# Ordering two weight streams in a decoder layer: output tiles behind the modulation ring, and fewer bytes loaded

## The chip, the cores and the metric

The kernel runs on the 8 cores of one Trainium2 chip. The cores exchange nothing; each computes 32 of the 256 tokens of the output and loads all the weights it needs itself. The metric is the device time of one execution in microseconds (us), on the slowest core.

## What is computed

```python
cs  = silu(c)                                       # c [1, 2048]
shift1, scale1, gate1, shift2, scale2, gate2 = cs @ w_ada + b_ada        # w_ada [2048, 6 * 2048]
h   = rmsnorm(x, g_pre_mix) * (1 + scale1) + shift1                      # x [256, 2048]
q_lat, kv_lat, k_rope, mq, mk, mv = split(h @ w_in)                      # 768, 512, 64, 1024, 1024, 1024
o_mla  = 8 heads on rmsnorm(q_lat) @ w_uq and rmsnorm(kv_lat) @ w_ukv, causal, rotary part of 64
o_moba = 8 heads on mq, mk, mv, causal, with a distance penalty (one block of 256 keys)
o   = concat(rmsnorm(o_mla), rmsnorm(o_moba))
x   = x + gate1 * rmsnorm(o @ w_out, g_post_mix)
h2  = rmsnorm(x, g_pre_ffn) * (1 + scale2) + shift2
q   = h2 @ w_peer_q; per head: top 16 of 128 keys in each half, top 16 of their 256 sums -> ids, gates
y2  = sum over 8 * 16 experts: (gelu(h2 . u_experts[id]) * gate) * v_experts[id]
out = x + gate2 * rmsnorm(y2, g_post_ffn)
```

All inputs are float32. Each core needs the keys and values of all 256 tokens, but the queries, the residual and everything after attention of its own 32 tokens alone.

## The kernel before

Weights come in two streams, each through four buffers of 16 KB a partition.

- `wring`, requested by SyncE (SP) in the order of `STREAM`: 8 tiles `p1` (latent and keys, 1600 KB each), 16 tiles `p2` (values and queries, 1408 KB), 3 `uq` (1536 KB), `uk`, `uv`, 8 `out`, 8 `pq` (2048 KB each), `sub` (1024 KB), 5 `gate2` (2048 KB). A tile is requested when TensorE has used the one four places earlier (`w_used`), and SP waits for that in order.
- `ring`, requested by GpSimd (POOL): 40 tiles `w_ada` of 2048 KB and then the first 3 of `gate2`, each requested when VectorE has used the one four places earlier (`ada_used`). Tiles 0 to 15 hold shift1 and scale1 in four quarters, 16 to 23 gate1, 24 to 31 shift2, 32 to 39 scale2. VectorE multiplies each by `cs` and adds it to `acc` (`ada(lo, hi)`, L784 and L787); TensorE sums `acc` over the partitions (`mod_sum`, and `mod_wide` for the last three).

Each engine has one program, written out in order; engines meet at semaphores. VectorE's order is the one the change touches: it uses ring tiles up to `ADA_AT[0]` = 20, waits for the latent's sum of squares (`kv_mm`, which TensorE gives after the ninth `p2` tile), normalises the latent, and uses further tiles at the places that `ADA_AT` names: to 23 after the latent, to 25 ahead of the rotary part, to 27 after the second softmax, to 36 after attention (`o_ok`, L879; ahead of these tiles it prepares `sel`, `csb` and `mixw`), to 38 after `x1`, to 40 after the norm of `x1`. `h2` needs all 40 and the output product, and `pq` needs `h2`. `sub` needs `pq`; the routing on VectorE (L912 to L958) gives the expert indices, and then POOL gathers 32 rows' tiles of `u_experts` and 32 of `v_experts` of 1 MB each into the buffers of `ring`. The eight `gate2` tiles are used by TensorE after `sub` (L600).

TensorE's `own_product` multiplies 32 rows by a weight tile of two chunks in 16 matmuls; the `p2` loop (L376, L382) does 16 matmuls a tile; `repeated` (L536) brings a row of `wide` to all tokens in 8 matmuls.

Every core loads `x` feature by feature with its own 32 tokens appended (`x_all`, 288 columns a chunk, `TA`), its own rows once more (`x_own` into `x1`), and a table `cst` of 2352 columns: the identity, the rotary exchange, a summing pattern, three masks with their distance penalties, cosines and sines, and a picking pattern. For the products with the gathered experts `h2` is split into three bf16 parts `hb` on 128 rows (4 column blocks of 32 tokens); they have to become `hbw`, 96 rows (3 parts of 32 tokens) of 2048. ScalarE does it by one transfer to DRAM (L732) and three back (L735), issued between 497.9 and 502.7 us; TensorE reads `hbw` from L583 on.

Of the kernel before, what the change touches and what calls it, by code (L numbers as in the profile page):

```python
# [99 lines left out]

def tables(core):

    t = np.zeros((P, C_ALL), np.float32)
# [9 lines left out]
    q = core * OWN + np.arange(OWN)[:, None]
    k = np.arange(T)[None, :]
    past = k <= q
    t[:, C_BIAS:C_BIAS + T] = np.tile(np.where(past, np.float32(0), np.float32(BIG)), (HS, 1))
    for h in range(MH):
        g, j = h // HS, h % HS
        slope = np.float32(2.0 ** (-(h + 1.0)))
        t[j * OWN:(j + 1) * OWN, C_BIAS + (1 + g) * T:C_BIAS + (2 + g) * T] = np.where(  # L120
            past, slope * (k - q).astype(np.float32), np.float32(BIG))
    inv = (np.float32(10000.0) ** (-np.arange(half, dtype=np.float32) / np.float32(half))).astype(np.float32)
    ang = (np.arange(T, dtype=np.float32)[:, None] * inv[None, :]).astype(np.float32)
    own = ang[core * OWN:(core + 1) * OWN]
    for off, f in ((C_COS, np.cos), (C_SIN, np.sin)):
        t[0:ROPE, off:off + T] = np.tile(f(own).T.astype(np.float32), (2, MH))
        t[0:ROPE, off + T:off + 2 * T] = np.tile(f(ang).T.astype(np.float32), (2, 1))
# [929 lines left out]
```

## Time and profile before

| | us |
|---|---|
| median of 3 runs | 776.99 (771.27 to 778.71) |
| the profiled execution | 772.34 |
| its span on the slowest core (core 4) | 770.5 |
| spans of the 8 cores | 763.6 to 770.5 |
| busy: TensorE matmuls, VectorE, ScalarE, GpSimd | 442.3, 315.6, 67.9, 83.4 |
| TensorE starts `p1`; `p2`; the `out` product; `pq` | 63.3; 204.0; 360.8; 494.7 |
| last `pq` tile's product ends; first gather issued; last `gate2` product ends | 535.7; 557.3; 571.3 |

The span runs from the first to the last instruction of the core. A view of stretches gives the mean rate of the core's DMA engines (GB/s) in each; MB and GB are powers of ten, KB is 1024 bytes, so that a tile of 2048 KB is 2.10 MB.

### The profile page before, as it was taken

To read this page: it belongs to the slowest core of one execution; us is meant where nothing else is said; L and a number is where in the kernel's file an instruction comes from. 1 tells how busy PE (TensorE), PEld (TensorE's weight loads), DVE (VectorE), ACT (ScalarE), POOL (GpSimd) and SP (SyncE) were. 2 spreads that over 40 slices of the span, in tenths; PEclk is the share of its full clock that TensorE was granted. 3 is DMA by queue.
4 is the path that set the end of the run, shared out by engine and by line. 5 is a ranking of instruction groups with operands and counts; after the bars stand their busy time and mean duration, and the time that the engine had idled before them with its cause. 6 is when DMAs were issued, how large, how long until landed. Compare 5 with 4: busy or idle time off the path is not lost.

```text
span 770.5 us, 4733 instructions; the slowest of 8 cores (763.6 to 770.5 us)
## 1 busy us (share of the span) xinstructions
PE 442.3 (57%) x1920; PEld 182.4 (24%) x1920; DVE 315.6 (41%) x375; ACT 67.9 (9%) x154; POOL 83.4 (11%) x111
## 2 busy tenths in 40 slices
PE   0508639967969986676322600535755555555664
PEld 0407437756523422152000100101110000110010
DVE  0673467456200531557542534400824334333333
ACT  1101010101200003021000100100010000100001
POOL 1000000000000000000000000000042222332210
PEclk9957859998988997796756555567876565655555
DMA  8999999999999899999999999899999999999995
GB/s 252 337 328 338 331 344 338 336 332 338 339 338 319 287 299 337 346 339 346 342 346 336 351 342 342 282 305 336 344 339 343 340 334 336 340 340 337 327 345 191
DMA packets 24083, 252.75 MB, mean 328 GB/s; under 512 B 2807, under 2 KB 3191, under 8 KB 3575
## 3 DMA queue, kind: packets, MB, share of 16 engines
q0 software_dynamic: 15408, 157.29, 59.5%
q1 hardware_dynamic: 8064, 94.32, 37.1%
q10 hardware_dynamic: 590, 0.84, 0.4%
q8 instruction: 15, 0.25, 0.1%
q14 instruction: 6, 0.05, 0.0%
HBM read 251.79 MB, written 0.66 MB: 328 GB/s over the span
## 4 chain that ended last, share of the span: by engine, by line
DMA 69%; PE 17%; DVE 9%; issue 2%; ACT 2%; POOL 1%; ACTq 0%; POOLq 0%; DVEq 0%
DMA ring<-w_ada 34%; DMA rows<-v_experts,idx 23%; DMA wring<-w_p 6%; PE ps L376 5%; DVE acc L787 5%; DMA wring<-w_pq 4%; DMA wring<-w_uk 3%; PE ps L617 2%; PE ps L363 2%; PE ps L528 2%; PE ps L382 1%; PE ps L358 1%; POOL rows L303 1%; PE ps L502 1%; DVE acc L784 1%
## 5 line engine op out<-in xcount | busy, mean ns | idle before, releaser
L787 DVE SCALAR_TENSOR_TENSOR acc<-ring,small,acc 128x1024 f32<-128x1024 f32 (+1 forms) x105 | 182.8, 1741 | 111.6 <-DMA ring<-w_ada 108.5
L969 DVE SCALAR_TENSOR_TENSOR dump<-rows,ps 128x1024 f32<-128x1024 f32 x64 | 75.6, 1219 | 127.5 <-DMA rows<-u_experts,idx 127.5
L617 PE MATMUL ps<-rows,mixw 128*32 128x512 f32 x256 | 58.1, 997 | 81.9 <-DMA rows<-v_experts,idx 81.9
L376 PE MATMUL ps<-wring,hT 128*128 128x512 f32 x128 | 64.9, 653 | 13.6 <-DMA wring<-w_p 12.8
L300 POOL DMA_DIRECT2D ring<-w_ada x40 | 21.8, 547 | 419.6 <-DVE acc L787 418.8
L363 PE MATMUL ps<-hT,wring 128*128 128x256 f32 x256 | 59.6, 386 | 0.0
L583 PE MATMUL ps<-hbw,sel 96*128 96x512 bf16 x128 | 57.1, 598 | 0.0
L528 PE MATMUL ps<-wring,oT 128*32 128x512 f32 x128 | 25.3, 939 | 45.8 <-DMA wring<-w_out 45.8
L363 PEld LDWEIGHTS ps<-hT,wring 128*128 128x128 f32 x256 | 47.3, 190 | 12.3 <-issue 6.5
L303 POOL DMA_INDIRECT rows<-u_experts,idx x32 | 29.9, 936 | 156.0 <-DVE gateT L958 78.7
L358 PE MATMUL ps<-hT,wring 128*128 128x256 f32 x128 | 35.5, 427 | 16.6 <-ACT hT L648 16.6
L376 PEld LDWEIGHTS ps<-wring,hT 128*128 128x128 f32 x128 | 25.2, 207 | 52.3 <-issue 35.1
L303 POOL DMA_INDIRECT rows<-v_experts,idx x32 | 29.8, 933 | 51.7 <-PE ps L617 50.5
L337 PE MATMUL ps<-ones,acc 128*128 128x1 f32 x64 | 10.9, 300 | 42.0 <-DVE acc L787 42.0
L528 PE MATMUL ps<-wring,h2T 128*32 128x512 f32 x128 | 23.0, 876 | 18.7 <-DMA wring<-w_pq 18.0
L358 PEld LDWEIGHTS ps<-hT,wring 128*128 128x128 f32 x128 | 27.3, 216 | 21.1 <-issue 16.8
L617 PEld LDWEIGHTS ps<-rows,mixw 128*32 128x32 f32 x256 | 6.1, 132 | 110.1 <-DMA rows<-v_experts,idx 110.1
L544 PE MATMUL ps<-acc,ones 128*32 128x512 f32 x24 | 5.8, 1061 | 44.4 <-DVE acc L787 41.7
L583 PEld LDWEIGHTS ps<-hbw,sel 96*128 96x128 bf16 x128 | 13.5, 127 | 65.8 <-issue 64.8
L771 DVE TENSOR_SCALAR rx<-ps 128x288 f32<-128x288 f32 (+1 forms) x2 | 0.9, 438 | 58.8 <-PE ps L389 58.8
L751 ACT ACTIVATE gelu<-dots 128x1 f32<-128x1 f32 x32 | 9.4, 295 | 168.5 <-DVE dump L969 168.5
L344 PE MATMUL ps<-sqx,ones 128*128 128x288 f32 x32 | 10.9, 514 | 21.3 <-ACT sqx L637 21.3
(181 smaller groups left out, 291.1 us busy)
## 6 DMA issues: line engine op xcount, KB each, us to landing
ring<-w_ada POOLq DMA_DIRECT2D x40, 2048.0 KB, 30.8
wring<-w_p SPq DMA_DIRECT2D x16, 1408.0 KB, 15.4
wring<-w_out SPq DMA_DIRECT2D x8, 2048.0 KB, 37.5
wring<-w_pq SPq DMA_DIRECT2D x8, 2048.0 KB, 36.8
wring<-w_p SPq DMA_DIRECT2D x8, 1600.0 KB, 31.1
wring<-w_gate SPq DMA_DIRECT2D x5, 2048.0 KB, 19.0
ring<-w_gate POOLq DMA_DIRECT2D x3, 2048.0 KB, 28.4
wring<-w_uq SPq DMA_DIRECT2D x3, 1536.0 KB, 28.5
```

Source lines behind the costliest of these rows:

```text
L300: pool.dma_start(ring[:, n % RING, :], src).then_inc(ada_full[n % RING], 16)
L303: pool.indirect_dma_start(rows[:, row, :], None, args[table], bass.IndirectOffsetOnAxis(ap=idx[:, t:t + 1], axis=0)).then_inc(full, 16)
L337: last = mm(ps[:, 7, c0:c0 + 1], acc[:, g % 2, m * P:(m + 1) * P], ones[:, 0:1], start=True, stop=True)
L344: last = mm(ps[:, 0, 0:TA], ones[:, :], sqx[:, k, :], start=k == 0, stop=k == KD - 1)
L358: mm(ps[:, b // 2, (b % 2) * T:(b % 2 + 1) * T], w[:, b * P:(b + 1) * P], hT[:, k, 0:T], start=k == 0 and b % 2 == 0, stop=k == KD - 1, sk ...
L363: last = mm(ps[:, 3 + b // 2, (b % 2) * T:(b % 2 + 1) * T], w[:, c0:c0 + P], hT[:, k, 0:T], start=k == 0 and b % 2 == 0, stop=k == KD - 1, ...
L376: mm(ps[:, n, :], hT[:, k, t * P:(t + 1) * P], w_tile(m)[:, c * 512:(c + 1) * 512], start=k == 0, stop=k == KD - 1)
L528: last = mm(ps[block_rows(j), bank, :], chunk(k), w_tile(m)[:, c0:c0 + CB], start=k == 0, stop=k == KD - 1)
L583: last = mm(ps[:, bank + n, :], sel[:, t, :], hbw[:, c0:c0 + CB], start=True, stop=True)
L617: last = mm(ps[block_rows(j), 0, :], mixw[:, t, :], rows[:, ROWS + t % ROWS, j * CB:(j + 1) * CB], start=t == 0, stop=t == OWN - 1)
L787: ins = stt(a, src, cs[:, k:k + 1], a, ALU.mult, ALU.add)
L969: stt(dump[hf][:, :], rows[:, t % ROWS, hf * (D // 2):(hf + 1) * (D // 2)], 1.0, flat(ps[:, bank:bank + 2, :]), ALU.mult, ALU.mult, accum_ ...
```

## The change

1. Four `out` tiles wait for the ring: ahead of `out` tiles 4, 5, 6 and 7 SP also waits until VectorE has used ada tiles 33, 35, 36 and 37.
2. `ADA_AT` is (23, 24, 26, 28): three more ring tiles are used ahead of the latent's norm, one after it, two and two at the next places, and all of the last 12 right after attention, ahead of `x1`. The two later stops are gone.
3. Each core has its own order of tokens: its own 32 come first (`places`). The appended columns and `x_own` go: `hT` has 256 columns a chunk, `x1` is made of them by a ScalarE copy, four transposes of TensorE and another ScalarE copy, ahead of `p1`. Positions in masks and rotary tables follow the order.
4. `cst` is loaded with 600 columns. The masks and penalties are computed by VectorE from one table of distances and two slopes; the picking pattern is copied from the identity; the rotary table comes by a transfer of its own (`turn`, 64 partitions of 2 KB, 128 KB), and VectorE copies the own tokens' part eight times over. This stands between VectorE's last early ring tile and its wait for `kv_mm`.
5. The three bf16 parts go from `hb` to `hbw` by twelve transfers inside SBUF (32 rows of 1 KB each), with no wait between.

```diff
-ADA_AT = (20, 23, 25, 27, 36, 38)
+ADA_AT = (23, 24, 26, 28)
+OUT_AFTER = {4: 33, 5: 35, 6: 36, 7: 37}
@@ loads and SP's stream
-            sp.dma_start(cst[:, :], args["cst"]).then_inc(ld_cst, 16)
-            sp.dma_start(x1[:, :], args["x_own"]).then_inc(ld_own, 16)
+            sp.dma_start(cst[:, 0:C_LOADED], args["cst"]).then_inc(ld_cst, 16)
+            sp.dma_start(turn[:, :, 1, :], args["turn"]).then_inc(ld_turn, 16)
             for m, (name, i, width) in enumerate(TILES):
                 if m >= WRING:
                     sp.wait_ge(w_used, m - WRING + 1)
+                if name == "out" and i in OUT_AFTER:
+                    sp.wait_ge(ada_used, ada_done(OUT_AFTER[i]))
@@ TensorE, ahead of p1
+            pe.wait_ge(own_in, 1)
+            pe.wait_ge(ld_cst, 16)
+            for c in range(CC):
+                last = nc.tensor.transpose(ps[:, 1, c * P:(c + 1) * P], stage[:, c * P:(c + 1) * P], ident)
+            last.then_inc(own_mm, 1)
             pe.wait_ge(x_aff, 1)
+            pe.wait_ge(own_ev, 1)
@@ TensorE, p2
-                    last = mm(ps[block_rows(j), 4, 0:n], hT[:, k, T:TA], w_tile(m)[:, HW + j * CB:HW + j * CB + n],
+                    last = mm(ps[block_rows(j), 4, 0:n], hT[:, k, 0:OWN], w_tile(m)[:, HW + j * CB:HW + j * CB + n],
@@ ScalarE
+            fn(stage[:, :].rearrange("p (c j t) -> p c j t", c=CC, j=HS),
+               hT[:, :, 0:OWN].rearrange("p (j c) t -> p c j t", c=CC), ACT.Copy).then_inc(own_in, 1)
             act.wait_ge(x_aff, 1)
             fn(rx[:, :], rx[:, :], ACT.Sqrt).then_inc(x_root, 1)
+            act.wait_ge(own_mm, 1)
+            fn(x1[:, :], ps[:, 1, :], ACT.Copy).then_inc(own_ev, 1)
...
             act.wait_ge(hb_part, 3)
-            act.dma_start(hb_dram, hb[:, :, :]).then_inc(hb_st, 16)
-            act.wait_ge(hb_st, 16)
             for part in range(3):
-                act.dma_start(hbw[block_rows(part), :].rearrange("t (j c) -> t j c", j=HS),
-                              hb_dram.rearrange("(j t) a c -> a t j c", j=HS)[part]).then_inc(hb_ld, 16)
+                for j in range(HS):
+                    act.dma_start(hbw[block_rows(part), j * CB:(j + 1) * CB], hb[block_rows(j), part, :]).then_inc(hb_ld, 16)
@@ VectorE
             ada(QUARTERS * QT + 1, ADA_AT[0])
+            dve.wait_ge(ld_cst, 16)
+            rel, mask, near = cst[:, C_REL:C_REL + T], cst[:, C_BIAS[0]:C_BIAS[0] + T], cst[:, C_BIAS[1]:C_BIAS[1] + T]
+            link(ts(mask, rel, 0.0, BIG, ALU.is_gt, ALU.mult))
+            link(stt(near, rel, cst[:, C_SLOPE:C_SLOPE + 1], mask, ALU.mult, ALU.add))
+            stt(rel, rel, cst[:, C_SLOPE + 1:C_SLOPE + 2], mask, ALU.mult, ALU.add)
+            copy(cst[0:R_ALL, C_PICK:C_PICK + R_ALL * OWN].rearrange("p (r t) -> p r t", r=R_ALL),
+                 cst[0:R_ALL, C_ID:C_ID + R_ALL].unsqueeze(2).to_broadcast([R_ALL, R_ALL, OWN]))
+            dve.wait_ge(ld_turn, 16)
+            for f in range(2):
+                ins = copy(turn[:, f, 0, :].rearrange("p (h t) -> p h t", h=MH),
+                           turn[:, f, 1, 0:OWN].unsqueeze(1).to_broadcast([ROPE, MH, OWN]))
+            link(ins)
             dve.wait_ge(kv_mm, 1)
...
-            ada(ADA_AT[3], ADA_AT[4])
+            ada(ADA_AT[3], ADA_TILES)
...
-            dve.wait_ge(ld_own, 16)
+            dve.wait_ge(own_ev, 1)
             stt(x1[:, :], t1[:, :], y_r, x1[:, :], ALU.mult, ALU.add).then_inc(x1_ok, 1)
-            ada(ADA_AT[4], ADA_AT[5])
             rms_inverse(n_r, S_N, D, n_mm, n_aff, n_root)
-            ada(ADA_AT[5], ADA_TILES)
```

## Rows read from the trace of the kernel before

**Rows 1.** The page's chain of work that ended last, by engine

```profile
DMA 69%; PE 17%; DVE 9%; issue 2%; ACT 2%; POOL 1%; ACTq 0%; POOLq 0%; DVEq 0%
DMA ring<-w_ada 34%; DMA rows<-v_experts,idx 23%; DMA wring<-w_p 6%; PE ps L376 5%; DVE acc L787 5%; DMA wring<-w_pq 4%; DMA wring<-w_uk 3%; PE ps L617 2%; PE ps L363 2%; PE ps L528 2%; PE ps L382 1%; PE ps L358 1%; POOL rows L303 1%; PE ps L502 1%; DVE acc L784 1%
```

**Rows 2.** The page's line of DMA packets, whole span

```profile
DMA packets 24083, 252.75 MB, mean 328 GB/s; under 512 B 2807, under 2 KB 3191, under 8 KB 3575
```

**Rows 3.** Stretches: each engine's busy us, then granted clock, DMA share, GB/s

```profile
0.00:200.00 200.00, 120.07 (x498) 93.88 (x499) 106.94 (x87) 15.99 (x21) 12.96 (x28) 0.84 0.99 328
200.00:240.00 40.00, 31.88 (x101) 12.78 (x101) 0.00 (x0) 4.21 (x8) 0.12 (x1) 0.87 0.98 332
240.00:300.00 60.00, 53.82 (x183) 19.33 (x182) 18.02 (x13) 1.34 (x6) 1.58 (x3) 0.94 0.94 307
300.00:487.00 187.00, 73.09 (x438) 25.47 (x442) 92.91 (x70) 18.35 (x43) 8.94 (x16) 0.64 1.00 342
487.00:532.00 45.00, 24.06 (x132) 4.87 (x124) 3.51 (x5) 2.37 (x4) 0.00 (x0) 0.69 0.91 299
532.00:740.00 208.00, 124.99 (x522) 23.77 (x522) 83.29 (x181) 21.07 (x62) 58.85 (x63) 0.62 0.99 339
```

**Rows 4.** Timeline of VectorE: start, us, instruction, idle before and its releaser

```profile
258.09 0.43 DVE L771 TENSOR_SCALAR rx<-ps 128x256 f32<-128x256 f32 x1 [58.80 <-PE ps L389]
...
354.41 0.69 DVE L879 TENSOR_TENSOR oT<-ps,vec 128x512 f32<-128x512 f32 x1 [1.21 <-PE ps L400]
...
358.62 14.30 DVE L787 SCALAR_TENSOR_TENSOR acc<-ring,small,acc 128x2048 f32<-128x2048 f32 x6
...
490.56 0.69 DVE L901 SCALAR_TENSOR_TENSOR sc<-ps,pf 128x512 f32<-128x512 f32 x1 [3.92 <-PE ps L536]
```

**Rows 5.** Timeline of TensorE's matmuls, 229 to 546 us

```profile
229.42 6.65 PE L376 MATMUL ps<-wring,hT 128*128 128x512 f32 x8 [6.19 <-DMA wring<-w_p]
...
237.58 3.70 PE L376 MATMUL ps<-wring,hT 128*128 128x512 f32 x8 [0.53 <-DMA wring<-w_p]
...
242.20 3.70 PE L376 MATMUL ps<-wring,hT 128*128 128x512 f32 x8
...
297.54 1.06 PE L382 MATMUL ps<-wring,hT 128*32 128x512 f32 x8
...
403.38 3.22 PE L528 MATMUL ps<-wring,oT 128*32 128x512 f32 x16 [8.38 <-DMA wring<-w_out]
415.60 3.64 PE L528 MATMUL ps<-wring,oT 128*32 128x512 f32 x16 [9.00 <-DMA wring<-w_out]
...
494.67 8.80 PE L528 MATMUL ps<-wring,h2T 128*32 128x512 f32 x64 [0.69 <-ACT h2T L724]
...
532.18 3.54 PE L528 MATMUL ps<-wring,h2T 128*32 128x512 f32 x16 [2.97 <-DMA wring<-w_pq]
...
545.04 1.47 PE L583 MATMUL ps<-hbw,sel 96*128 96x512 bf16 x6
```

**Rows 6.** DMA queue of GpSimd, 106 to 132 us: packets, MB, share of engines

```profile
q0 software_dynamic: 590, 8.55, 96.5%
```

**Rows 7.** DMA issues: tile and source, queue, count, KB each, median us to landing

```profile
hT<-x_all SPq DMA_DIRECT2D x1, 2304.0 KB, 15.9
...
cst<-cst SPq DMA_DIRECT2D x1, 1176.0 KB, 26.3
...
hb_dram<-hb ACTq DMA_DIRECT2D x1, 384.0 KB, 2.9
hbw<-hb_dram ACTq DMA_DIRECT2D x3, 128.0 KB, 20.2
x<-x_own SPq DMA_DIRECT2D x1, 256.0 KB, 34.6
```

**Rows 8.** Timeline of all engines around one ring issue, 313 us

```profile
313.45 1.28 DVE L784 TENSOR_SCALAR acc<-ring,small 128x2048 f32<-128x2048 f32 x1
313.83 1.02 POOL L300 DMA_DIRECT2D ring<-w_ada  x1 [36.21 <-DVE acc L787]
```

**Rows 9.** Timeline of GpSimd: the first gather

```profile
557.29 0.98 POOL L303 DMA_INDIRECT rows<-u_experts,idx  x1 [78.68 <-DVE gateT L958]
```

More of the change, by code:

```diff
@@ L28 @@
 OWN = T // CORES
-TA = T + OWN
 KD = D // P
@@ L66 @@
 C_ID, C_ROT, C_SUM, C_IOTA = 0, 128, 192, 320
-C_BIAS = 336
-C_COS, C_SIN = C_BIAS + 3 * T, C_BIAS + 3 * T + 2 * T
+C_SLOPE = 336
+C_REL = C_SLOPE + 8
+C_LOADED = C_REL + T
+C_BIAS = (C_LOADED, C_LOADED + T, C_REL)
+C_COS, C_SIN = C_LOADED + 2 * T, C_LOADED + 4 * T
 C_PICK = C_SIN + 2 * T
@@ L98, in ada_done, with places, turns @@
     return KD * g + rows * (i + 1)
+def places(core):
+    return (core * OWN + np.arange(T)) % T
+def turns(core):
+    half = ROPE // 2
+    inv = (np.float32(10000.0) ** (-np.arange(half, dtype=np.float32) / np.float32(half))).astype(np.float32)
+    ang = (places(core).astype(np.float32)[:, None] * inv[None, :]).astype(np.float32)
+    return np.ascontiguousarray(np.stack([np.tile(f(ang).T.astype(np.float32), (2, 1)) for f in (np.cos, np.sin)], 1))
 def tables(core):
-    t = np.zeros((P, C_ALL), np.float32)
+    t = np.zeros((P, C_LOADED), np.float32)
     t[:, C_ID:C_ID + P] = np.eye(P, dtype=np.float32)
@@ L109, in tables @@
     t[:, C_SUM:C_SUM + P] = np.tile(np.eye(OWN, dtype=np.float32), (HS, HS))
-    for r in range(R_ALL):
-        t[r, C_PICK + r * OWN:C_PICK + (r + 1) * OWN] = 1.0
     t[:, C_IOTA:C_IOTA + PK] = np.arange(PK, dtype=np.float32)[None, :]
[L113 to L116, printed above, removed]
     for h in range(MH):
         g, j = h // HS, h % HS
[L119 to L127, printed above, removed]
+        t[j * OWN:(j + 1) * OWN, C_SLOPE + g] = 2.0 ** (-(h + 1.0))
+    q = core * OWN + np.arange(OWN)[:, None]
+    t[:, C_REL:C_REL + T] = np.tile((places(core)[None, :] - q).astype(np.float32), (HS, 1))
     return t
@@ L145, in build @@
     z = 147456
-    hT = at("hT", z, [P, KD, TA])
+    hT = at("hT", z, [P, KD, T])
     qT = at("qT", z, [P, CC, HS, OWN])
@@ L167, in build @@
     z = 165888
-    sqx = at("sqx", z, [P, KD, TA])
+    sqx = at("sqx", z, [P, KD, T])
     mkT = at("mkT", z, [P, MH, T])
@@ L193, in build @@
     qn = at("qn", z + 7552, [P, CC, 2, OWN])
-    rx = at("rx", z + 8576, [P, TA])
+    rx = at("rx", z + 8576, [P, T])
     gg2 = at("gg2", z + 9728, [P, CB])
@@ L228, in sem @@
             return ctx.enter_context(nc.semaphore(name))
-        ld_vec, ld_x, ld_cst, ld_own, ld_wide, st_out = map(sem, ("ld_vec", "ld_x", "ld_cst", "ld_own", "ld_wide", "st_out"))
+        ld_vec, ld_x, ld_cst, ld_turn, ld_wide, st_out = map(sem, ("ld_vec", "ld_x", "ld_cst", "ld_turn", "ld_wide", "st_out"))
+        own_in, own_mm, own_ev = map(sem, ("own_in", "own_mm", "own_ev"))
         w_full = [sem(f"w_full{q}") for q in range(WRING)]
@@ L262, in w_tile @@
             return wring[:, m % WRING, :]
+        turn = cst[0:ROPE, C_COS:C_COS + 4 * T].rearrange("p (f s t) -> p f s t", f=2, s=2)
         def flat(tile):
@@ L343, in _ @@
             for k in range(KD):
-                last = mm(ps[:, 0, 0:TA], ones[:, :], sqx[:, k, :], start=k == 0, stop=k == KD - 1)
+                last = mm(ps[:, 0, 0:T], ones[:, :], sqx[:, k, :], start=k == 0, stop=k == KD - 1)
             last.then_inc(x_mm, 1)
+            pe.wait_ge(own_in, 1)
[3 more added lines that the diff above has]
+            last.then_inc(own_mm, 1)
             pe.wait_ge(x_aff, 1)
+            pe.wait_ge(own_ev, 1)
             for k in range(KD):
@@ L603, in _ @@
                     pe.wait_ge(sel_ok, 1)
-                    pe.wait_ge(hb_ld, 16 * 3)
+                    pe.wait_ge(hb_ld, 16 * 3 * HS)
                     pe.wait_ge(key_ev, 1)
@@ L814, in _ @@
             dve.wait_ge(x_mm, 1)
-            mean_eps(rx[:, :], ps[:, 0, 0:TA], D).then_inc(x_aff, 1)
+            mean_eps(rx[:, :], ps[:, 0, 0:T], D).then_inc(x_aff, 1)
             dve.wait_ge(x_root, 1)
             link(recip(rx[:, :], rx[:, :]))
-            tt(hT[:, :, :], hT[:, :, :], per_token(rx[:, :], KD, TA), ALU.mult).then_inc(xr_ok, 1)
+            dve.wait_ge(own_in, 1)
+            tt(hT[:, :, :], hT[:, :, :], per_token(rx[:, :], KD, T), ALU.mult).then_inc(xr_ok, 1)
             ada(2, QT)
@@ L838, in biased @@
                 for g in range(2):
-                    c0 = C_BIAS + table[g] * T
+                    c0 = C_BIAS[table[g]]
                     ins = stt(sc[:, g0 + g, :], ps[:, bank, g * T:(g + 1) * T], scale, cst[:, c0:c0 + T], ALU.mult, ALU.add)
@@ L1045 @@
     for core in range(CORES):
-        own = x[core * OWN:(core + 1) * OWN]
-        maps.append({**shared, "cst": tables(core),
-                     "x_all": np.ascontiguousarray(feature_major(np.concatenate([x, own])).reshape(P, -1)),
-                     "x_own": np.ascontiguousarray(own.reshape(OWN, HS, CB).transpose(1, 0, 2).reshape(P, CB))})
+        maps.append({**shared, "cst": tables(core), "turn": turns(core),
+                     "x_all": np.ascontiguousarray(feature_major(x[places(core)]).reshape(P, -1))})
     nc = bacc.Bacc("TRN2", target_bir_lowering=False, num_devices=1)
```

4 lines of the change are left out of this document (1 added, 3 removed).

## The prediction

> **What bounds the kernel now.** I read the chain of waits first: DMA is 69% of it, the modulation weights alone 34% [rows 1]. So the question is whether the DMA engines are full, not which engine is busy. The page's packet line gives the load, 252.75 MB [rows 2]; the table of stretches gives the rate in each [rows 3]. Full means 339 to 342 GB/s there (300 to 487, 532 to 740 us). At 341 the load takes 741 us of the 770.5 us span, so about 29 us are not full. Two holes are in reach of this change: 240 to 300 us at 307 GB/s, and 487 to 532 us at 299. The rest is the first microseconds, the tail, and crumbs.
>
> Where the first hole comes from: VectorE idles 58.8 us until 258.09, waiting for the latent's norm [rows 4], with four ring tiles landed and none requested; the projection's tiles are then fetched alone, each when TensorE frees one (starts 237.58 and 242.20, 4.6 us a tile) [rows 5]: 1.44 MB in 4.6 us is 312 GB/s. The second: VectorE is done with the ring's last tile 3.92 us before 490.56, waits there for TensorE's sum of it [rows 4], then makes h2, and `pq` starts at 494.67 [rows 5]; its first four tiles had long landed, so the next could only be requested then, and the product waits for weights until 532.18 [rows 5].
>
> A cost is therefore priced as bytes at 0.341 MB/us, and a wait as the time for which both queues have nothing requested. When both have work they share evenly: out tiles start 12.2 us apart (403.38, 415.60) [rows 5], twice the 6.15 us of 2.10 MB at full rate. The ring's queue alone also fills the engines: 96.5% of their time at 106 to 132 us [rows 6].
>
> **Part 1, fewer bytes.** x_all loses 256 of its 2304 KB, x_own's 256 KB go, cst falls from 1176 to 300 KB with a turn table of 128 KB, and the write of 384 KB to DRAM goes [rows 7]. The first three are 1260 KB, 1.29 MB, 3.8 us, all ahead of a full stretch. The last is 0.39 MB, 1.15 us, but lies partly in the second hole. Together 3.8 to 4.9 us; I take 4.5.
>
> What comes in their place costs engines, not bytes. ScalarE copies 128x512 once in and once out and TensorE transposes four blocks in the first 60 us, while p1 waits for ada tiles and for nothing of this; bounds 0 and, were p1 to wait, the 2 us of their own length. VectorE builds three bias tables and two turn tables, seven instructions of up to 512 elements, 0.7 us each by the 128x512 ones [rows 4], 2 to 5 us; they stand ahead of the wait of 58.8 us, of which some 40 remain. Without that cover they would delay kv by their own 2 to 5 us. The q products read 256 in place of 288 columns: nothing on the path. x1, which took 34.6 us to land, is now a copy, hidden too.
>
> One effect falls on GpSimd. Its issue of a ring tile took 1.02 us at 313.83, during a VectorE tensor_scalar of 1.28 us that began at 313.45 [rows 8], against 0.53 for the others. The Trainium skill, "SBUF — State Buffer", section "SBUF: two separate sides", says such a VectorE operation locks GpSimd out while it writes descriptors. By that rule the new copies each hold one issue for at most their own length; four tiles are already requested then, so the sum is the same by either.
>
> **Part 2, three more tiles before the latent's norm.** Tiles 20 to 22 are used as they land (about 207, 217, 227 us), so 24 to 26 are requested near 212, 222, 232 in place of 267 to 277. The ring then takes half the rate until about 270, and the projection, now short of tiles, gets a tile per 8.5 us in place of 4.6. The engines stay full, as they were at 332 GB/s from 200 to 240 [rows 3]. Its end slips: by 200 us 65.6 MB have come [rows 3]; all that is due by p2's last tile, ring tile 27 included, is 97.5 MB, so that tile lands at 200 + 31.9/0.341 = 293 us at the earliest. With 1 to 7 us more of TensorE's own work (one tile took 6.54 + 1.06) p2 ends at 295 to 301, or at 307 if TensorE has to catch up at 4.6 us a tile. Before, it ended near 298.6 (297.54 + 1.06 [rows 5]). Attention took 56.4 us more (354.41 + 0.69 is o_ok, 355 [rows 4]), 3 to 5 less if uk's tile no longer waits behind the ring. So o_ok at 353 to 362 us, I take 357, about even with before, though one more ring tile is in. The hole held 34 GB/s x 60 us = 2.0 MB, 6.0 us. Some of it will reopen when p2 runs at TensorE's pace again; bounds 0 and 6.0, I take 4.5, since 200 to 240 shows the full case.
>
> Late next: both rings can only hold what was requested. Through ring tile 31 and out tile 3 that is 123.2 MB, reached at 200 + 57.6/0.341 = 369 us. The next request comes 8.4 us after o_ok (VectorE's three set-up steps until 358.62 [rows 4], then one tile of 4.8). So the engines stay full if o_ok is before 361.
>
> **Part 3, four out tiles wait for the ring.** SP stands still before out 4, 5, 6, 7 until ada tiles 33, 35, 36, 37 are used; queued behind on SP are all pq tiles. POOL's queue is passed by nothing. With o_ok at 357 VectorE uses a tile per 4.8 us, DMA brings one per 6.15: it stays fed. Tile 33 is used near 387, out 4 requested then; out 5 near 405, out 6 413, out 7 425. From there both share: out 7 and ada 39 land near 442 to 445. Bytes by then are 148.3 MB plus a part of pq 0, where before 161 MB had come by 487 us (the first four stretches of [rows 3] summed). h2 needs no prefetch, so it is early. Its tail is longer: y's norm and x1 now follow the last ada tile, and TensorE sums shift2 and scale2 after out 7 (3.6 for the last out tile, 5.3 for three repeated rows at the length of `pq`'s matmuls, 2 x 3.9 [rows 4], some 4 for norms), so pq starts near 464, 30 us before 494.67. Meanwhile pq 0 to 3 and three gate2 tiles, 14.7 MB or 43 us, are requested: the hole (42 GB/s x 45 us = 1.9 MB, 5.5 us) is covered with 20 us to spare. I take all 5.5; bounds 3 (what the small packets hold) and 5.5. pq's last tile then lands near 512 instead of 532, the gathers begin near 537 instead of 557.29 [rows 9]. But of this 20 us 5 to 6 are only moved: 1.8 MB more gate2 weights are still to come and share with the gathers. That is the same sum, seen from its end.
>
> **Part 4, bf16 parts inside SBUF.** ScalarE issues 12 moves of 32 KB where it issued four; 128 KB took 20.2 us to land [rows 7], beside one full queue. TensorE needed them at 545.04 [rows 5], some 40 us after issue. Now they go near 467 and are needed near 525. Nothing on the path.
>
> **Sum.** 4.5 + 4.5 + 5.5 = 14.5 us from the profiled execution's 772.34: 757.8 (span 756). The median of the three runs is 4.65 above that execution, so 776.99 - 14.5 = 762.5. A measurement tells 1%, 7.8 us, from no change.
>
> **Rivals.** (a) *The first hole only moves.* For: SP's and POOL's requests are bounded, and p2 slips. If o_ok comes at 371, the engines run dry for 10 us: 772.5. Against: bytes put it at 357. (b) *Only one hole is filled*: 4.5 + 5.5 with nothing from p2, or p2 alone: about 767.5, still over 1%. (c) *Slower.* Same place, another price: if p2's tiles yield whole turns to all four extra ring tiles (4 x 6.15 = 24.6 us), and TensorE, starved, stays at its lower clock, as for the tile at 229.42 (6.65 us against 3.70 at 237.58 [rows 5]), o_ok comes at 376 to 400. From 361 on each microsecond is lost one for one, since SP holds the out tiles; from o_ok = 383 the kernel is over 1% slower, and at 390 it is 762.5 + 29 = 791.5. Against: the even share at 403 to 416, and the clock that came back within a tile at 237.58. (d) *The moves come late.* Each of 16 engines has 24 packets of 1 KB; if each waits for a 16 KB row of both other queues (2 x 16.4 KB at 21.3 GB/s an engine, 1.5 us), they land after 37 us, near 504, still 20 us before use. Only if the twelve moves ran one after the other at 13 us or more each would they reach the gathers: at 20.2 us each 240 us, a loss of over 100 us, which the three overlapping ones of before speak against. The Trainium skill, "DMA: Bandwidth & Descriptors", section "Queues, rings and completion order", states that turn by turn sharing of packets; its section "Bandwidth" calls transfers under 64 KB descriptor-dominated. Neither moves the sum. (e) *The order does not do what it says*: tile 22 landing after kv's sum would delay kv; it lands 30 us ahead.
>
> **Chances.** Forecast 0.75; (a) 0.10; (b) 0.08; (c) 0.05; (d) and (e) 0.02, of which I count half as no change. Faster by over 1% is forecast and (b), 0.83; within 1% 0.12; slower 0.05. Range: everything recovered, 4.9 + 6.0 + 5.5 + 1 (200 to 240) = 17.4, gives 759.6, less the 3.7 us by which the three runs scatter, 756; above, (b) and near to (a), 771.
>
> **What will show it.** 240 to 300 and 487 to 532 us near 340 GB/s, 251.1 MB in all; ring issues at about 208, 218, 228; pq's first product near 464 and its last tile near 512; gathers from about 537; last gate2 product 20 us or more after them; the rate from 355 to 390 with the ring alone still 340. Wrong if any stretch between 300 and 390 falls below 330 GB/s, which would mean rival (a) or (c), or if the rate with one queue is lower.

## The result and the profile after

The changed kernel took 762.96 us (median of 10, 758.69 to 766.68); the kernel before, run beside it, 772.93 us (10 runs). The ratio is 0.9857, 95% interval 0.9825 to 0.9889: 11 us faster, 8.6 to 13.5 (the two medians differ by 10.0). The profiled execution took 761.52 us, its span on core 7, the slowest, is 759.7 us, 10.8 below that of before. Executions in which one die shows a lower granted clock and is over 1% slower than the other are left out of ratios and means, so the trace of e1 is not read, and of e5's trace only the four cores with a granted clock of 0.72 are.

The packets and the chain, for [rows 2] and [rows 1]: 1.69 MB less, and the wait for ring tiles is 26% of the chain where it was 34%.

```profile
DMA packets 24083, 251.06 MB, mean 330 GB/s; under 512 B 2935, under 2 KB 3447, under 8 KB 3703
...
DMA 71%; PE 16%; DVE 8%; issue 2%; ACT 2%; POOL 1%; POOLq 0%; ACTq 0%; DVEq 0%; SPq 0%
```

Stretches of the changed kernel (busy us of PE, PEld, DVE, ACT, POOL, then granted clock, DMA share, GB/s), for [rows 3]:

```profile
0.00:200.00 200.00, 126.53 (x519) 99.05 (x520) 107.50 (x88) 18.12 (x28) 13.08 (x28) 0.84 0.98 329
200.00:240.00 40.00, 29.87 (x90) 10.41 (x92) 14.66 (x12) 2.20 (x4) 1.58 (x3) 0.87 0.99 340
240.00:300.00 60.00, 48.31 (x162) 17.54 (x155) 8.46 (x8) 0.42 (x1) 0.53 (x1) 0.94 0.97 324
300.00:355.00 55.00, 38.29 (x266) 19.62 (x264) 27.23 (x35) 15.74 (x37) 2.11 (x4) 0.84 0.94 314
355.00:441.00 86.00, 22.34 (x116) 3.95 (x120) 50.78 (x25) 0.00 (x0) 5.27 (x10) 0.60 1.00 343
...
487.00:532.00 45.00, 26.93 (x148) 6.08 (x152) 2.72 (x18) 3.07 (x4) 0.00 (x0) 0.61 0.99 346
532.00:740.00 208.00, 123.83 (x480) 22.66 (x473) 85.09 (x171) 19.19 (x62) 60.01 (x64) 0.61 0.99 338
```

The hole before `pq` is gone: 346 GB/s against 299. The hole at 240 to 300 us is half closed, 324 against 307, but there is a new one at 300 to 355, where before 341 GB/s were moved. In microseconds at 341 GB/s (length x (1 - rate/341)): before 1.1 + 6.0 + 0 = 7.1 us between 200 and 355, after 0.1 + 3.0 + 4.4 = 7.5. The three early tiles moved the hole and closed nothing.

These are the rows of the slowest core of each trace. Over all eight cores the mean rate at 240 to 300 us is 318 GB/s before (307 to 322) and 327 after, at 300 to 355 us 337 and 328, at 487 to 532 us 305 (293 to 324) and 346. By these means 4.9 us were not full between 200 and 355 before and 4.6 after, which says the same; but the first hole was 4.1 us on the mean core, not the 6.0 of the slowest.

Where the first hole went is seen in slices of 5 us, and in the rows of the two queues (start, us, instruction, idle before and its releaser):

```profile
310.00:315.00 5.00, 3.39 (x24) 1.06 (x19) 2.30 (x8) 3.33 (x7) 0.00 (x0) 0.50 0.97 334
315.00:320.00 5.00, 5.00 (x30) 1.21 (x27) 4.85 (x5) 0.00 (x0) 0.53 (x1) 0.79 0.39 144
320.00:325.00 5.00, 3.82 (x28) 1.22 (x26) 4.95 (x4) 1.24 (x3) 0.53 (x1) 0.89 0.97 334
```

```profile
203.72 0.53 POOL L308 DMA_DIRECT2D ring<-w_ada  x1 [8.43 <-DVE acc L803]
213.80 0.53 POOL L308 DMA_DIRECT2D ring<-w_ada  x1 [9.55 <-DVE acc L803]
223.55 0.53 POOL L308 DMA_DIRECT2D ring<-w_ada  x1 [9.22 <-DVE acc L803]
278.11 0.53 POOL L308 DMA_DIRECT2D ring<-w_ada  x1 [54.03 <-DVE acc L803]
319.29 0.53 POOL L308 DMA_DIRECT2D ring<-w_ada  x1 [40.66 <-DVE acc L803]
...
546.97 0.98 POOL L311 DMA_INDIRECT rows<-u_experts,idx  x1 [101.89 <-DVE gateT L984]
```

```profile
304.13 0.33 SPq L297 DMA_DIRECT2D wring<-w_uk  x1
317.37 0.33 SPq L297 DMA_DIRECT2D wring<-w_uv  x1
```

The first four are the requests of ring tiles 24 to 27. Tile 27, requested at 278.11, has long landed when tile 28 is requested, at 319.29 only, because VectorE uses tile 24 behind the first softmax. On the other queue uk, requested at 304.13, has landed by 318; the next request, uv, waits until TensorE has used the first uq tile, at 317.37. For some 3 us, about 316 to 319, neither queue has anything to fetch; from 318 to 319 the DMA engines moved nothing at all. All eight buffers were full then: ring tiles 24 to 27 in the one stream, the three uq tiles and uk in the other, all landed and none used up. The first of each to come free hung on the first softmax and on the first uq product, both behind `p2`.

That place can be worked out as an estimate. The 97.5 MB that the prediction counts through ring tile 27 and `p2`, with three uq tiles (4.7 MB) and uk (2.1 MB), are 104.3 MB; 65.8 had come by 200 us (329 GB/s), so at 341 GB/s the buffers are full at 200 + 38.5/0.341 = 313 us. Before, `p2` ended 5 us sooner, and uv (310.82) and ring tile 27 (313.83, [rows 8]) were requested while uk was still on its way: TensorE waited for it until 323.12. These are rows of the kernel before:

```profile
310.82 0.33 SPq L289 DMA_DIRECT2D wring<-w_uv  x1
```

```profile
323.12 3.64 PE L460 MATMUL ps<-wring,qn 128*32 128x512 f32 x16 [3.33 <-DMA wring<-w_uk]
```

VectorE, for [rows 4] (o_ok is the end of attention): the wait for the norm fell from 58.8 to 43.6 us, o_ok is where it was (354.40 against 354.41), h2 begins 21 us earlier.

```profile
223.17 0.28 DVE L845 TENSOR_SCALAR cst<-cst 128x256 f32<-128x256 f32 x1
...
268.80 0.42 DVE L787 TENSOR_SCALAR rx<-ps 128x256 f32<-128x256 f32 x1 [43.62 <-PE ps L403]
...
354.40 0.69 DVE L907 TENSOR_TENSOR oT<-ps,vec 128x512 f32<-128x512 f32 x1 [0.75 <-PE ps L414]
...
469.62 0.69 DVE L927 SCALAR_TENSOR_TENSOR sc<-ps,pf 128x512 f32<-128x512 f32 x1 [3.23 <-PE ps L550]
```

TensorE, for [rows 5]: starved `p2` tiles in front (5.3 to 6.0 us for the first eight matmuls after each wait), tiles at 4.6 us behind, out 4 at 412.88, `pq` from 473.74 with its last tile at 520.42 (532.18 before).

```profile
255.72 5.33 PE L390 MATMUL ps<-wring,hT 128*128 128x512 f32 x8 [3.99 <-DMA wring<-w_p]
...
299.37 3.70 PE L390 MATMUL ps<-wring,hT 128*128 128x512 f32 x8
...
412.88 3.47 PE L542 MATMUL ps<-wring,oT 128*32 128x512 f32 x16 [27.85 <-DMA wring<-w_out]
...
473.74 3.64 PE L542 MATMUL ps<-wring,h2T 128*32 128x512 f32 x16 [0.69 <-ACT h2T L742]
...
520.42 3.64 PE L542 MATMUL ps<-wring,h2T 128*32 128x512 f32 x16 [3.83 <-DMA wring<-w_pq]
...
555.88 3.60 PE L614 MATMUL ps<-wring,csb 128*32 128x512 f32 x16 [3.76 <-DMA wring<-w_gate]
```

From the first gather to the end of the span 212.7 us pass, before 213.2: all of the gain was made ahead of the gathers (557.29 to 546.97, 10.3 us).

### The profile page after: what moved, and what is told of

Read it like the earlier page. It is cut to its first block, busy times and chain, and to the rows that moved or that the text cites. A ratio compares the mean times of both kernels' runs of the same rounds, so it can differ in the third digit from the quotient of the medians.

```text
span 759.7 us, 4763 instructions; the slowest of 8 cores (753.3 to 759.7 us)
## 1 busy us (share of the span) xinstructions
PE 451.2 (59%) x1924; PEld 186.0 (24%) x1924; DVE 317.1 (42%) x381; ACT 68.1 (9%) x156; POOL 83.1 (11%) x111
## 4 chain that ended last, share of the span: by engine, by line
DMA 71%; PE 16%; DVE 8%; issue 2%; ACT 2%; POOL 1%; POOLq 0%; ACTq 0%; DVEq 0%; SPq 0%
DMA ring<-w_ada 26%; DMA rows<-v_experts,idx 23%; DMA wring<-w_p 9%; DMA wring<-w_pq 8%; DMA wring<-w_out 5%; DVE acc L803 5%; PE ps L390 4%; PE ps L631 2%; PE ps L377 2%; PE ps L542 2%; PE ps L372 1%; PE ps L396 1%; PE ps L453 1%; POOL rows L311 1%; DVE acc L800 1%
## 5 line engine op out<-in xcount | busy, mean ns | idle before, releaser
L377 PE MATMUL ps<-hT,wring 128*128 128x256 f32 x256 | 60.6, 390 | 0.0
L377 PEld LDWEIGHTS ps<-hT,wring 128*128 128x128 f32 x256 | 48.1, 193 | 12.9 <-issue 6.9
L372 PE MATMUL ps<-hT,wring 128*128 128x256 f32 x128 | 37.5, 445 | 16.0 <-ACT hT L666 16.0
L542 PE MATMUL ps<-wring,h2T 128*32 128x512 f32 x128 | 26.0, 954 | 25.1 <-DMA wring<-w_pq 24.4
L372 PEld LDWEIGHTS ps<-hT,wring 128*128 128x128 f32 x128 | 28.3, 225 | 20.9 <-issue 16.2
L597 PEld LDWEIGHTS ps<-hbw,sel 96*128 96x128 bf16 x128 | 13.3, 127 | 65.8 <-issue 62.9
L542 PEld LDWEIGHTS ps<-wring,oT 128*32 128x32 f32 x128 | 4.5, 148 | 89.5 <-DMA wring<-w_out 77.5
L938 DVE MAX8 rwork<-rwork 128x8 f32<-128x128 f32 (+1 forms) x6 | 1.6, 326 | 52.9 <-ACT rwork L759 52.9
L352 PE MATMUL ps<-sqx,ones 128*128 128x256 f32 x32 | 9.1, 454 | 19.5 <-ACT sqx L651 19.5
## 6 DMA issues: line engine op xcount, KB each, us to landing
wring<-w_p SPq DMA_DIRECT2D x16, 1408.0 KB, 15.8
ring<-w_gate POOLq DMA_DIRECT2D x3, 2048.0 KB, 43.6
```

The lines of the kernel that those rows point to most:

```text
L372: mm(ps[:, b // 2, (b % 2) * T:(b % 2 + 1) * T], w[:, b * P:(b + 1) * P], hT[:, k, 0:T], start=k == 0 and b % 2 == 0, stop=k == KD - 1, sk ...
L377: last = mm(ps[:, 3 + b // 2, (b % 2) * T:(b % 2 + 1) * T], w[:, c0:c0 + P], hT[:, k, 0:T], start=k == 0 and b % 2 == 0, stop=k == KD - 1, ...
L542: last = mm(ps[block_rows(j), bank, :], chunk(k), w_tile(m)[:, c0:c0 + CB], start=k == 0, stop=k == KD - 1)
L597: last = mm(ps[:, bank + n, :], sel[:, t, :], hbw[:, c0:c0 + CB], start=True, stop=True)
```

## The experiments

Twelve runs, e1 to e12, were made on three chips. The kernel before had medians of 780.2, 768.2 and 773.7 us beside them (e1 to e4, e5 to e8, e9 to e12), so ratios are compared, each to the kernel before of its own group. The time of an execution is that of its slowest core. The last column has the mean span of all eight cores instead, less that of the kernel before, in us, over the same executions, with two standard errors.

| kernel | loads | early tiles | hold | ratio, 95% interval | mean of the cores |
|---|---|---|---|---|---|
| the changed kernel | small | 3 | yes | 0.9857 (0.9825 to 0.9889) | (not recorded) |
| the same again (e5) | small | 3 | yes | 0.985 (0.9806 to 0.9893) | -9.3 ± 2.4 |
| e1, e10 | small | 0 | no | 0.9903 (0.9874 to 0.9932), 0.9889 (0.9848 to 0.9929) | -7.3 ± 1.1, -7.6 ± 1.9 |
| e6, e11 | old | 0 | yes | 0.9976 (0.9940 to 1.0011), 0.9965 (0.9931 to 0.9998) | -2.4 ± 1.2, -1.7 ± 1.0 |
| e2 | small | 0 | yes | 0.9859 (0.9804 to 0.9914) | -10.5 ± 1.1 |
| e3 | small | 3 | no | 0.9937 (0.9902 to 0.9972) | -5.2 ± 1.5 |
| e4 | old | 3 | yes | 0.9999 (0.9968 to 1.0031) | -1.3 ± 1.2 |
| e7, e8 | small | 3, 2 | yes | 0.986 (0.9814 to 0.9906), 0.9861 (0.9808 to 0.9915) | -9.9 ± 1.5, -10.2 ± 1.6 |
| e12 | small, parts through DRAM | 3 | yes | 0.989 (0.9841 to 0.9938) | -7.0 ± 1.8 |
| e9, the kernel before | old | 0 | no | 1.000 (0.9966 to 1.0034) | -0.8 ± 1.3 |

"Hold" stands for the waits of the four out tiles; all but e1, e9 and e10 also use the last 12 or 13 ring tiles right after attention. So from e1 to e2, and from e9 to e6 and e11, two things change together, the hold and the two late stops; e3 takes back the hold alone.

### Smaller loads alone (e1, e10)

```diff
-ADA_AT = (23, 24, 26, 28)
-OUT_AFTER = {4: 33, 5: 35, 6: 36, 7: 37}
+ADA_AT = (20, 23, 25, 27, 36, 38)
+OUT_AFTER = {}
...
-            ada(ADA_AT[3], ADA_TILES)
+            ada(ADA_AT[3], ADA_AT[4])
...
             stt(x1[:, :], t1[:, :], y_r, x1[:, :], ALU.mult, ALU.add).then_inc(x1_ok, 1)
+            ada(ADA_AT[4], ADA_AT[5])
             rms_inverse(n_r, S_N, D, n_mm, n_aff, n_root)
+            ada(ADA_AT[5], ADA_TILES)
```

> The changed kernel with the order of before: ring tiles used up to 20, 23, 25, 27, 36 and 38 at the old places, and no out tile waits for the ring. What is left of the change is the smaller load (own token order, short table, moves inside SBUF). Theory A (time is bytes at 341 GB/s plus the time in which the DMA engines are not full): 1.69 MB less is 4.9 us, both holes of before stay (240 to 300 us near 307 GB/s, 487 to 532 near 299): ratio to before 0.9935. Theory B (the order of the streams carries the whole gain and the bytes lie beside other waits): ratio 1.000.

> The smaller loads alone, once more. Measured first: ratio 0.9903 (0.9874 to 0.9932). Theory A: span shorter than before by 4.9 us, non-full time as before: ratio 0.9935. Theory C (the loads are worth more than their bytes): ratio 0.990, and its profile must show the non-full time 2 to 3 us below that of before, most likely in the first 200 us or in the hole before pq, where the write to DRAM and its three reads were.

Measured 0.9903 and 0.9889: 7.5 and 8.6 us of 773. The loads are worth more than their 4.9 us, which neither interval holds. Beside e9 on the same chip: e10's `p2` starts 4.4 us earlier (200.57 to 196.17), o_ok 4.7, the first gather 5.8 (554.64 to 548.84). The hole before `pq` is a little narrower, in the same stretch as above, first e9, then e10:

```profile
487.00:532.00 45.00, 24.81 (x132) 5.43 (x132) 3.20 (x5) 2.58 (x5) 0.00 (x0) 0.65 0.92 304
```

```profile
487.00:532.00 45.00, 27.31 (x184) 6.94 (x188) 2.72 (x8) 5.10 (x8) 0.00 (x0) 0.74 0.94 312
```

That is 1.1 us on the slowest cores; over all eight the mean rate is 313 GB/s in e9 and 322 in e10, 1.2 us. The mean spans of these two executions differ by 5.5 us (763.5 and 758.0). Bytes and this hole make 6 us of the 7 that the runs show; what the last microsecond is was not found. Theory B, that bytes are hidden, has fallen.

### Three early tiles undone (e2)

```diff
-ADA_AT = (23, 24, 26, 28)
+ADA_AT = (20, 23, 25, 27)
```

> The changed kernel with the ring tiles used at 20, 23, 25, 27 as before, but all later ones right after attention and the four out tiles still behind the ring: only the three early tiles are undone. Theory A: in the changed kernel's profile the non-full time from 200 to 355 us is 7.5 us (3.0 at 240 to 300, 4.4 at 300 to 355), before it was 7.1 in total; so the early tiles gain nothing, the hole only moved: within 1.5 us of the changed kernel, ratio to before 0.986. The prediction on record: 4.5 us slower than the changed kernel, ratio 0.9915.

Measured 0.9859, the ratio of the changed kernel, as theory A had it. The prediction on record, 0.9915, is just outside the interval (to 0.9914). With four executions that alone is thin: the two ratios could differ by 4.9 us either way. The means of the cores, -10.5 ± 1.1 here against -9.3 ± 2.4 for e5, leave no room for a gain of 4.5 us by the early tiles. And the profile shows the mechanism: the first hole is back, the second never opens.

```profile
240.00:300.00 60.00, 50.66 (x183) 18.85 (x185) 18.67 (x15) 4.07 (x11) 1.58 (x3) 0.94 0.96 315
300.00:355.00 55.00, 35.02 (x242) 17.75 (x234) 29.81 (x36) 12.12 (x28) 2.60 (x4) 0.75 1.00 339
```

### No hold (e3)

```diff
-OUT_AFTER = {4: 33, 5: 35, 6: 36, 7: 37}
+OUT_AFTER = {}
```

> The changed kernel with no out tile waiting for the ring. Theory A: the ring shares with out and pq tiles again, its last tile lands near 475 instead of 451 us, pq 0 to 3 have landed before h2 is ready, and as h2's tail is now longer (y, x1 and the norm follow the last ring tile, 8 us more), the hole before pq is as wide as before or wider: 5.5 to 10 us slower than the changed kernel, ratio 0.992 to 0.998. Rival: the hold only shifts the same bytes, and the gathers wait for the same sum: ratio as the changed kernel, 0.986.

0.9937, 6 us slower than the changed kernel, as theory A had it. The ring shares with out and pq tiles again, `pq` starts at 496.66 (473.74 in the changed kernel), and the hole before it is back. Over the eight cores the stretch moves 308 GB/s.

```profile
487.00:532.00 45.00, 25.13 (x142) 5.74 (x146) 4.13 (x8) 3.30 (x7) 0.00 (x0) 0.69 0.87 297
```

These 6 us are not what the hold is worth to the kernel before. e3 keeps the early tiles and has y's norm and x1 behind the last ring tile, and on the same chip it is some 2 us slower by the means of the cores than e1, which has neither of these and no hold either. The step from e1 to e2, which adds the hold and takes the two late stops out, is worth 3.2 us by them.

### The order without the loads (e4), and the hold alone (e6, e11)

```diff
-ADA_AT = (20, 23, 25, 27, 36, 38)
+ADA_AT = (23, 24, 26, 28)
+OUT_AFTER = {4: 33, 5: 35, 6: 36, 7: 37}
...
+                if name == "out" and i in OUT_AFTER:
+                    sp.wait_ge(ada_used, ada_done(OUT_AFTER[i]))
```

made in the kernel before, with the two late stops of `ada` taken out; e6 and e11 have `ADA_AT = (20, 23, 25, 27)` instead.

> The kernel before with the change's order of ring tiles (23, 24, 26, 28, all later ones after attention) and its hold on the out tiles, but with its own loads and the parts moved through DRAM. Theory A: the second hole is gone (5.5 us, and 1 us elsewhere), the first only moved: 6 us faster than before, ratio 0.992. The prediction on record: 4.5 + 5.5 = 10 us, ratio 0.987. Theory C (the smaller loads are worth more than their bytes, since they stand ahead of the chain): the order alone gives under 3 us, ratio above 0.996.

> The kernel before with its loads and its early places (ring tiles used at 20, 23, 25, 27), but all later ring tiles right after attention and the four out tiles held behind the ring. Theory A2 (the hold is worth the second hole, and the early tiles, which made the order-only kernel no faster, cost what it gained by a new hole of 6 us between 300 and 355 us): 5.5 to 6.5 us faster than before, ratio 0.992 to 0.993, 300 to 355 us full. Theory C (the order is worth nothing without the smaller loads): ratio 0.998 to 1.002.

> The hold alone, once more. Measured first: ratio 0.9976 (0.9940 to 1.0011). Theory A: the hole before pq is gone (5.5 us): ratio 0.993. Theory D (the hold closes that hole, but its own longer tail and later out product open 2 to 3 us elsewhere, between 487 and 560 us): ratio 0.997, and its non-full time 2 to 3 us below that of before, not 5.5.

e4: 0.9999. It missed theory A's 0.992 and the prediction's 0.987; the order by itself is worth nothing that can be measured in the time, 1.3 ± 1.2 us in the mean of the cores. e6 and e11: 0.9976 and 0.9965, 1.9 and 2.7 us, a third to a half of theory A2's 5.5 to 6.5; e6's interval includes no change, e11's just does not. The stretches say why, first of e4, then of e11:

```profile
240.00:300.00 60.00, 48.62 (x154) 17.62 (x153) 8.47 (x8) 0.42 (x1) 0.53 (x1) 0.91 0.98 331
300.00:355.00 55.00, 41.91 (x276) 20.55 (x274) 25.39 (x30) 13.34 (x31) 1.63 (x4) 0.84 0.93 302
487.00:532.00 45.00, 17.28 (x88) 2.80 (x80) 0.00 (x0) 0.00 (x0) 0.00 (x0) 0.64 0.99 332
```

```profile
240.00:300.00 60.00, 52.54 (x179) 18.80 (x178) 17.87 (x12) 0.42 (x1) 1.58 (x3) 0.94 0.91 301
300.00:355.00 55.00, 34.85 (x261) 17.80 (x258) 31.93 (x39) 15.70 (x37) 2.60 (x4) 0.83 1.00 342
487.00:532.00 45.00, 21.23 (x100) 4.01 (x100) 0.00 (x0) 0.83 (x2) 0.00 (x0) 0.71 1.00 336
```

In e4 the early tiles turned the first hole into a larger one behind it: 1.8 + 6.3 us, where e11 has 7.0 + 0. The hold closes the hole before `pq`, but with the parts going through DRAM only to 332 or 336 GB/s. Beside e9, e11's gathers start 2.7 us earlier (551.96), as its median says; 4.2 us come from before `pq` (304 to 336), 1.8 us were lost at 240 to 300 (311 to 301), for which no part of the hold is a cause. It is chance of the slowest core: over all eight the means there are 324 and 320. Over all eight the stretch before `pq` goes from 313 to 333 GB/s, 2.6 us, and 532 to 560 us from 342 to 334, which costs 0.7; the difference, 1.9 us, is what e11 gains (1.7 ± 1.0). Theory C, that the order pays only together with the smaller loads, is open: on top of them it is worth 0.4% (e1 and e10 against the changed kernel), alone 0.0 (e4, within 0.3%), and part of the difference has a cause, the parts through DRAM (e12 below). Theory D, that the hold's own tail opens a hole of 2 to 3 us at 487 to 560, is borne out for those 0.7 us only.

### More ring tiles right after the norm (e7, e8)

```diff
-ADA_AT = (23, 24, 26, 28)
+ADA_AT = (23, 25, 26, 28)    # e7
+ADA_AT = (22, 25, 26, 28)    # e8
```

> The changed kernel with two ring tiles used after the latent's norm and one before the rotary part (places 23, 25, 26, 28). In the changed kernel DMA falls to 144 GB/s from 315 to 320 us, when uk has landed and neither uv nor a ring tile is requested. Here ring tile 28 is requested near 283 us and lands in that time. Theory A: the hole at 300 to 355 goes (4.4 us), the projection ends 2 to 3 us later but attention still before 361: 3 to 4 us faster than the changed kernel, ratio 0.981. Rival (a tile more ahead of attention delays the projection by its own 6 us, and attention with it, so the hole moves again): within 1 us of the changed kernel.

> The changed kernel with places 22, 25, 26, 28: two early tiles in place of three, three after the latent's norm. Same tiles requested ahead of attention as in the kernel with two after the norm, but the projection gets more of the rate before the norm and less after. Theory A: the same time as that one within 1.5 us. Rival: what counts is how early the norm comes; it comes 6 us sooner here, so 2 us or more faster than it.

0.986 and 0.9861: no gain in either, so e7's theory A (0.981) is missed and its rival is right, and e8 takes the same time as e7, as its own theory A had it. First e7, then e8:

```profile
240.00:300.00 60.00, 48.03 (x152) 17.58 (x152) 12.01 (x10) 0.42 (x1) 1.55 (x2) 0.89 0.98 324
300.00:355.00 55.00, 38.98 (x260) 20.76 (x260) 21.80 (x28) 13.45 (x32) 1.58 (x3) 0.84 0.96 312
```

```profile
240.00:300.00 60.00, 50.97 (x158) 18.63 (x157) 16.71 (x12) 0.42 (x1) 2.08 (x3) 0.90 0.97 313
300.00:355.00 55.00, 36.66 (x257) 19.62 (x255) 22.38 (x31) 15.73 (x37) 1.58 (x3) 0.84 1.00 341
```

e7 has attention later (o_ok's instruction at 359.63) and the second hole as wide as in the changed kernel; e8 has the second hole closed and the first open. However the ring tiles are dealt out (e2, e7, e8, the changed kernel), the time not full between 200 and 355 us is 5 to 7.5 us on the slowest core. Over all cores it is 3.4 to 4.9 us in the six kernels' traces that stop at 20 and are read (before, e2, e6, e9, e10, e11), 3.0 in e8, 4.6 in e7, and 4.6 to 7.4 in those that stop at 23 and 24 (the changed kernel, e3, e4, e5, e12). The three early tiles gain nothing, and cost 1 to 2 us if anything.

### The changed kernel and the kernel before again (e5, e9)

> The changed kernel itself, beside the next three on one chip. Ratio 0.986 to the kernel before, as measured.

> The kernel before itself, for its profile on the chip of the next three. Ratio 1.000; non-full time (span less 252.75 MB at this chip's full rate) 26 to 29 us, with holes at 240 to 300 us (5 to 6 us) and 487 to 532 us (5 to 6 us).

Both ratios as expected; e9's holes are 5.3 and 4.9 us, the second just under the range.

### The bf16 parts through DRAM (e12)

```diff
-            for part in range(3):
-                for j in range(HS):
-                    act.dma_start(hbw[block_rows(part), j * CB:(j + 1) * CB], hb[block_rows(j), part, :]).then_inc(hb_ld, 16)
+            act.dma_start(hb_dram, hb[:, :, :]).then_inc(hb_st, 16)
+            act.wait_ge(hb_st, 16)
+            for part in range(3):
+                act.dma_start(hbw[block_rows(part), :].rearrange("t (j c) -> t j c", j=HS),
+                              hb_dram.rearrange("(j t) a c -> a t j c", j=HS)[part]).then_inc(hb_ld, 16)
```

> The changed kernel with the bf16 parts moved through DRAM as before (one write, a wait, three reads). Theory A: 0.39 MB more, 1.15 us, and nothing waits for it: ratio 0.9875 against 0.986 for the changed kernel. Theory C2 (in the changed kernel both queues are full when the parts move, so the write, the wait and the small reads cost more than their bytes or hold TensorE's first product with them): 3 us or more slower than the changed kernel, ratio 0.990 or more.

0.989, 2.5 us slower than the changed kernel's 0.9857, but the intervals overlap, and 0.989 lies between the two theories: unclear. The means of the cores (-7.0 ± 1.8, against -9.3 ± 2.4 for e5 on another chip) do not separate them either. The issues and the stretch tell more. With both queues full the write lands after 15.8 us, not 2.9 [rows 7], and the stretch moves 334 GB/s against 346:

```profile
hb_dram<-hb ACTq DMA_DIRECT2D x1, 384.0 KB, 15.8
hbw<-hb_dram ACTq DMA_DIRECT2D x3, 128.0 KB, 19.2
```

```profile
487.00:532.00 45.00, 22.54 (x124) 4.60 (x128) 0.00 (x0) 1.20 (x2) 0.00 (x0) 0.58 0.99 334
```

In all four kernels that use the DRAM copy and the hold (e4, e6, e11, e12) this stretch moves 332 to 336 GB/s, in all that use the moves inside SBUF and the hold (the changed kernel, e2, e7, e8) 345 to 348. At 45 us that is 1.5 us. It holds on every core: 326 to 340 GB/s on the 32 cores of the one group, 342 to 349 on the 32 of the other. So the small traffic costs rate when the hole is closed; that the kernel's time is longer by it is not shown.

## Why the prediction was right, and the term that was mis-sized

The way and the range held: forecast 762.5 us, measured 762.96. But the kernel before was measured at 772.93, not at the 776.99 that I started from, so the absolute number is closer than the reasoning deserves. The gain was forecast as 14.5 us and is 11 (8.6 to 13.5), and it comes out that near because the errors have both signs: part 1 was some 3 us too low, part 2 4.5 too high, part 3 some 2.5 too high. Rival (b), 10 us with nothing from the first hole, was nearer to the measured gain and to what happened than the forecast.

- Part 1, fewer bytes, taken at 4.5. By the load 1.69 MB or 4.9 us; alone 7.5 and 8.6 us by the ratios, 7.3 and 7.6 by the means of the cores. Too low by 3 us or so, of which the profiles show about one beyond the bytes.
- Its replacements on the engines were hidden, as said: the VectorE tables ended at 225 with 43.6 us of waiting left (2.1 us of work, the lower bound), TensorE's four transposes took 0.60 us at 28.5, `p1` started at 57.3 instead of 63.3. One ring issue of GpSimd, 223.55 to 224.08, fell among the new VectorE operations. It ran beside the two scalar_tensor_tensor and ended before the copies, and it took 0.53 us like all others, so what the prediction takes from the Trainium skill, "SBUF — State Buffer", section "SBUF: two separate sides", was not put to the test by the copies.
- Part 2, three tiles earlier, taken at 4.5: this is the step that failed. Measured nothing (e2 equal to the changed kernel). The requests came some 8 us sooner than forecast (204, 214, 224 against 212, 222, 232), `p2` ended at 304, inside 295 to 307, o_ok at 355 against 357. What was wrong is the step from the end of `p2` to o_ok, in which the engines were taken as full. The prediction asked when all buffers would be full for ring tile 31 and out tile 3 (369 us), which holds only once attention has used up the tiles before them. It did not ask it for the place before: with ring tile 27 and uk the buffers are full at 313 us by the same sum, the next requests hung on the first uq tile's use and on the first softmax, both behind `p2`, and `p2` ended 5 us later than before. The price was off as well: 6.0 us is the first hole of the slowest core, the mean core had 4.1. Rival (a) named this place with the wrong trigger (o_ok after 361) and twice the price.
- Part 3, the hold, taken at 5.5, is mis-sized too. The hole went, as forecast (6.2 us by its stretch on the slowest cores: 299 to 346 GB/s; 305 to 346 over all cores). But the time gained 1.9 and 2.7 us on the old loads (e6, e11) and about 3 on the small ones (e1 to e2: 3.4 by the ratios, 3.2 by the means). With the parts through DRAM the hole closes to 333 GB/s only, with the small loads it was narrower from the start (e10), and 0.4 to 0.7 us come back at 532 to 560 us. `pq` started at 473.7, not 464, and its last tile came 8 us later than forecast; the new hole at 300 to 355 (4.4 us) and what was left of the old (3.0) are of that size, where the prediction had allowed 1.5. The gathers came at 547, not 537. The repayment of 5 to 6 us during the gathers did not occur: the lead at the last pq tile was 11.8 us instead of 20, at the first gather 10.3 and at the end 10.8; last gate2 product 559.5, 12.5 us after the first gather (before 14).
- Part 4, taken at nothing on the path: nothing waited for the moves (landed 9.1 to 25.5 us after their issues at 477 to 485, used at 538). They save 1.15 us of bytes and, with the hold, another 1.5 us of rate in that stretch, which I had not seen. By the Trainium skill, "DMA: Bandwidth & Descriptors", section "Queues, rings and completion order", each DMA engine takes the queues in turn, packet by packet. The prediction's estimate of 37 us, with turns of 16 KB, was too long: none landed more than 25.5 us after its issue.
- Rivals (c), (d) and (e) did not come: 355 to 441 us moved 343 GB/s, and within it the ring alone kept the full rate, 342 from 385 to 400 us (out 4 was requested at 395.58). The prediction's own sign of being wrong did: a stretch under 330 GB/s between 300 and 390 (300 to 355, 314), which it had put down to rival (a) or (c).

## What to carry to other kernels

When DMA is the bound, count bytes and count the microseconds in which no queue has a request; moving a stream earlier gains only if the *next* request of each queue, in its own order, is free to go, so walk the request lists through the stretch and write beside each the event that frees it. A hole closed in one place reopens where the next request is tied to late work; dealing the same buffers out differently (e2, e7, e8, the changed kernel) gave four times equal within what could be measured. Ask of every stretch, and not only of the last, what all the buffers can hold and when that has landed. Holding back prefetches of the one stream so that the needed stream gets the whole rate closed a hole where a chain hung on the last tile (here 2 to 3 us of time for a hole of 5), and small transfers that hardly mattered in a hole lower the rate once it is closed. Price a hole from all cores: the slowest core of a trace is often the one whose hole was widest (before, 307 GB/s where the mean is 318).

## What the runs showed of the hardware

- With both main queues loaded, a write of 384 KB to DRAM landed after 14.5 to 17.2 us (e4, e6, e11, e12), against 2.9 and 3.3 us in the hole before `pq`, with them nearly empty (before, e9).
- Twelve moves of 32 KB inside SBUF took ScalarE's queue 0.57 to 1.03 us each to issue (three of 128 KB from DRAM 0.33 to 0.91) and landed after a median of 17.4 us (14.9 to 15.6 in e1, e2, e3, e5, e7, e8, e10).
- With the writes to DRAM and the reads back, 487 to 532 us moved 326 to 340 GB/s, with the moves inside SBUF 342 to 349 (four kernels each, all cores).
- The same program ran at medians of 768.2, 772.9, 773.7 and 780.2 us on four occasions, three of them on known, different chips: 1.6% apart, more than the whole change (1.4%). 355 to 441 us moved 338 to 344 GB/s in all traces but e1's.
